# Seven PSUM banks shared by the scan and its filler instead of a fixed split into private banks and a ring of four

## The diff under test

`RS` becomes banks 1 to 7, and `SA`, `YO` ("O" and "S") draw from it too; only "Y" keeps bank 0 for itself. Within `RS` a take no longer goes round: it is given the bank whose last reader stands first in `ORDER`. For that, each take notes the place in `ORDER` of the step that will empty its bank (`EMPTIED`), which is its own step except for four kinds: scores are emptied in `ex`, `S4` in `S5`, "O" in `S2a`, "S" in `SU`. The choice is made when the program is built, by place in the order and not by time. No instruction is added, removed or moved on any engine; what changes is which bank a matmul writes, which a reader reads, and which semaphore PE waits for before a take.

```diff
     FREE = {}
     RPOS = {}
+    EMPTIED = {}
     SLAB_DONE = {}
 
-    def psum(banks, key, *free):
+    def psum(banks, key, until, *free):
-        i = RPOS.get(banks, 0)
-        RPOS[banks] = i + 1
-        b = banks[i % len(banks)]
+        if banks == RS:
+            b = min(banks, key=lambda k: EMPTIED.get(k, -1))
+        else:
+            i = RPOS.get(banks, 0)
+            RPOS[banks] = i + 1
+            b = banks[i % len(banks)]
+        EMPTIED[b] = until
...
-    RS = (3, 5, 6, 7)
-    BY, BO, BL, BS = (0,), (1,), (2,), (4,)
+    RS = tuple(range(1, 8))
+    BY = (0,)
...
+        at_step = [0]
+        place = {s: i for i, s in enumerate(ORDER)}
+
+        def reader(key):
+            kind = {"sc": "ex", "S4": "S5", "O": "S2a", "S": "SU"}.get(key[0])
+            return place[(kind,) + key[1:]] if kind else at_step[0]
 
         def take(banks, key, *free):
-            bank, was = psum(banks, key, *free)
+            bank, was = psum(banks, key, reader(key), *free)
...
-        for step in ORDER:
+        for at_step[0], step in enumerate(ORDER):
...
-                bank = take(BL, step, (S("Lt"), n + 1))
+                bank = take(RS, step, (S("Lt"), n + 1))
...
-                bank = take(BO, ("O", t, p), (S("y_o"), n + 1))
+                bank = take(RS, ("O", t, p), (S("y_o"), n + 1))
...
-                bank = take(BS, ("S", t, p), (S("SU"), n + 1))
+                bank = take(RS, ("S", t, p), (S("SU"), n + 1))
```

## The computation

```python
sc_b, sc_c, sc_x, z, xbc, dt_raw, q, gates = jnp.split(xn @ w_in, splits, axis=-1)
conv_u, sc_new = causal_depthwise_conv(sc_c * sc_x, sc_hist, sc_conv_w)
y_a = (sc_b * conv_u) @ w_sc_out                                  # branch A: short convolution
xs, bm, cm = jnp.split(silu(conv(xbc)), ...)                      # branch B: SSD scan, chunks of 128
y_ssd, ssm_new = ssd_fn(xs, dt, a, bm, cm, ssm_s0)
y_ssd = (y_ssd + ssm_d[:, None] * xs).reshape(bsz, seq, SSM_D_INNER) * jax.nn.silu(z)
y_b = group_rmsnorm(y_ssd, ssm_norm_w, SSM_GROUPS) @ w_ssm_out
scores = jnp.einsum('blhd,bmhd->bhlm', qh, mem_k) * (ATTN_HEAD_DIM ** -0.5)
probs = jax.nn.softmax(scores, axis=-1)                           # branch C: attention into 256 memory tokens
y_c = jnp.einsum('bhlm,bmhd->blhd', probs, mem_v).reshape(...) @ w_attn_o
merged = g_a * y_a + g_b * y_b + g_c * y_c
```

## Where the time went without the edit

| | |
|---|---|
| median of 3 runs | 2095.54 us (2091.86 to 2363.97) |
| the profiled execution's own time | 2092.99 us |
| its span on the slowest core, core 2 | 2091.4 us |
| spans of the 8 cores | 2080.0 to 2091.4 us |
| busy: PE, DVE, ACT, POOL | 1874.8, 997.5, 901.5, 431.9 us |

### Its profile

The page is one execution under the profiler, slowest core; times in us unless marked ns, Lnnn a source line. Parts: engine busy times, 40 slices in busy tenths (PEclk is TensorE's granted clock), DMA queues, the critical chain, the costliest instruction groups (busy, mean ns, idle before and its releaser), DMA issues.

```text
span 2091.4 us, 37228 instructions; the slowest of 8 cores (2080.0 to 2091.4 us)
## 1 busy us (share of the span) xinstructions
PE 1874.8 (90%) x12258; PEld 935.7 (45%) x12258; DVE 997.5 (48%) x2208; ACT 901.5 (43%) x2034; POOL 431.9 (21%) x570
## 2 busy tenths in 40 slices
PE   3898989868899988988999898988999988899997
PEld 2454544333444444444444444434444444454542
DVE  3347777221234786533435676724425458643212
ACT  3455654122245665413536565513426556531211
POOL 0003432000001433203310243302320153310000
PEclk9999999989999999999999999999999999999998
DMA  8866768999988877898966454587985322265543
GB/s 195 173 121 131 134 131 166 215 194 178 193 203 195 196 163 161 209 244 213 252 180 191 127 130 109 142 212 203 266 205 204 114 82 84 99 164 134 149 118 95
DMA packets 63178, 348.97 MB, mean 167 GB/s; under 512 B 7136, under 2 KB 8800, under 8 KB 36864
## 3 DMA queue, kind: packets, MB, share of 16 engines
q0 software_dynamic: 27968, 161.30, 42.6%
q1 hardware_dynamic: 35024, 185.29, 25.3%
HBM read 405.18 MB, written 69.56 MB: 227 GB/s over the span
## 4 chain that ended last, share of the span: by engine, by line
PE 68%; DMA 14%; ACT 6%; DVE 6%; issue 5%; POOL 1%; DVEq 0%; SPq 0%; ACTq 0%; POOLq 0%
PE ps L697 34%; DMA WR<-wpk 9%; PE ps L987 6%; PE ps L926 4%; PE ps L787 4%; PE ps L769 3%; PE ps L943 3%; DMA wsc<-WR 2%; DMA G<-x_sample 2%; PE ps L702 1%; PE ps L815 1%; PE ps L813 1%; ACT Ltt L1272 1%; ACT sCt L1337 1%; PE ps L866 1%
## 5 line engine op out<-in xcount | busy, mean ns | idle before, releaser
L697 PE MATMUL ps<-G,WR 128*128 128x512 bf16 (+1 forms) x4224 | 945.0, 374 | 62.8 <-ACT sCt L1337 30.0
L697 PEld LDWEIGHTS ps<-G,WR 128*128 128x128 bf16 x4224 | 403.7, 99 | 481.1 <-issue 102.4
L1862 POOL DMA_DIRECT2D WR<-wpk x115 | 63.8, 555 | 851.1 <-PE ps L702 264.8
L1467 DVE SCALAR_TENSOR_TENSOR sA<-sA,ps 128x512 f32<-128x512 f32 x96 | 66.0, 687 | 235.8 <-PE ps L943 144.6
L1461 DVE TENSOR_TENSOR HB<-sA,ps 128x512 bf16<-128x512 f32 x88 | 60.2, 688 | 238.6 <-PE ps L697 169.8
L1272 ACT ACTIVATE Ltt<-ps,nbi 128x128 bf16<-128x128 f32 x512 | 146.2, 373 | 50.8 <-PE ps L815 50.4
L987 PE MATMUL ps<-WR,HB 128*128 128x512 bf16 x704 | 156.0, 382 | 7.3 <-DMA WR<-wpk 3.1
L787 PE MATMUL ps<-WR,G 128*128 128x512 bf16 x512 | 123.2, 394 | 18.9 <-DVE HB L1467 16.7
L1381 ACT ACTIVATE sA<-ps 128x512 f32<-128x512 f32 x88 | 52.1, 597 | 173.7 <-PE ps L697 173.5
L926 PE MATMUL ps<-G,WR 128*128 128x512 bf16 x512 | 120.9, 379 | 6.0 <-DVE G L1692 4.6
L943 PE MATMUL ps<-YN,WR 128*128 128x512 bf16 x512 | 118.1, 384 | 0.0
(11 more groups left out here) (253 smaller groups left out, 2760.7 us busy)
## 6 DMA issues: line engine op xcount, KB each, us to landing
WR<-wpk POOLq DMA_DIRECT2D x73, 1024.0 KB, 11.7
WR<-wsc SPq DMA_DIRECT2D x71, 1024.0 KB, 6.2
wsc<-WR SPq DMA_DIRECT2D x27, 1024.0 KB, 10.0
WR<-wpk POOLq DMA_DIRECT2D x32, 768.0 KB, 10.1
WR<-wsc SPq DMA_DIRECT2D x32, 768.0 KB, 4.8
G<-st_ssmT POOLq DMA_DIRECT2D x12, 1024.0 KB, 12.1
sssmT<-G POOLq DMA_DIRECT2D x12, 1024.0 KB, 9.8
wsc<-WR SPq DMA_DIRECT2D x12, 768.0 KB, 6.9
```

Source lines behind the costliest of these rows:

```text
L697: ins = pe.eng.matmul(bank[:, t0:t0 + cn], w3[:, k, c0:c0 + 128], G1[:, k, t0:t0 + cn], start=k == 0, stop=k == 7)
L1467: return dve.eng.scalar_tensor_tensor(out=out, in0=in0, scalar=scalar, in1=in1, op0=op0, op1=op1)
L1862: eng.dma_start(out=WR[i % NSLOT][:, 0:n], in_=src).then_inc(loaded(i)[0], 16)
```

## On the chip

Change in run time: -1.5%.

The changed kernel takes 2062.24 us, the median of 4 runs (2059.8 to 2066.41), against 2094.05 us of the kernel before beside it: a ratio of 0.9854, with a 95% interval from 0.9829 to 0.9879. The prediction said 2060, between 2040 and 2088. In some executions the cores of one die ran at a lower clock than the others; all ratios here leave these out, the medians do not, and for e7 and e12, which had several of them, only the ratio and the trace count.

A forecast was written before the change was run, and what follows sets the result against it. PE's work plus its idle time bound the kernel, and the change could act only on idle time and clock. From 2093.0 us, minus 39 of waits, minus 10 of clock, plus 16 given back: 2060 us, range 2040 to 2088.

The forecast's parts named there:

- What bounds the kernel, and the place of the gain: PE's work plus idle time make the span; waiting less can bring at most the scans' 75.8 us of PE idle time.
- Score banks: In the scans, PE's 36.9 us of waits for ACT's exponentials to empty score banks: 33.5 go, 3.4 stay.
- Place one: A take given A2's bank, emptied by DVE's product into ub: tile 2's 2.13 us wait vanishes, tile 0 keeps 1.7.
- z banks: Projections' z bank waits: 5.0 us go in tiles 1 and 2; tile 3's 8.9 stay, SA losing 0.6 there.
- Tile 0's front: Start of tile 0's scan: SA's new wait for DVE's last s_tok bank offsets the 2.8 us of z waits; zero, 3 either way.
- O, S and SA cost nothing; seven banks add room: Leaving private banks costs nothing while DVE lags under 6 us; seven banks last near 6 us, four some 5.
- Clock: In the scans of tiles 0 to 2, six stretches at clock 0.50 behind bank waits go, 1.7 us each: 10 us.
- Rival D: The waits go, but the clock falls as before: 2070 us; chance 0.55 together with the forecast.
- What is late next: An earlier PE meets late DVE and ACT in the scans: 16 us given back, 8 at ynb and "Y".
- the end of branch A: First output projection and av wait for DVE's last products, so about 2 us returns per tile: 8 us.
- rival B: DVE becomes the bound: waits move from score banks to DVE's products, near 2084 us; chance 0.25.
- After the scan: Stages outside the scans lose nothing; if tile 0's weight loads did not follow PE, its 4 us would be lost.

The follow-up runs named there:

- e7: Changed kernel without DVE's two softmax-normalising multiplies per pair of heads; ratio 0.9825 [0.9742, 0.9907] to the kernel before.
- e12: e2 once more, in more rounds; ratio 0.9848 [0.9828, 0.9868] to the kernel before.
- e6: Changed kernel with its new banks, but PE also waits for the exponentials wherever the kernel before did; 2091.34 us, ratio 0.9979.
- e1: Changed kernel without its rule: all seven banks shared, but taken in turn; 2085.37 us, ratio 0.997 to the kernel before.
- e8: e3 without DVE's two softmax-normalising multiplies per pair of heads; 2045.65 us, ratio 0.9754 to the kernel before.
- e4: Changed kernel with tile 0's scan back on the old private banks and ring of four; 2066.22 us, ratio 0.9871 to the kernel before.
- e3: Changed kernel, but banks that DVE empties count as emptied six places later in the order; 2057.85 us, ratio 0.9845 to the kernel before.
- e11: e3 once more, in more rounds; median 2057.0 us, ratio 0.9814 [0.9797, 0.983] to the kernel before.
- e2: Changed kernel with the old private banks for SA, O and S, the rule acting only inside the old ring of four; 2066.69 us, ratio 0.9871.
- e9: Kernel before without DVE's two softmax-normalising multiplies per pair of heads; 2093.55 us, ratio 0.9998.

## Afterwards

### Why the prediction was right, and where it was not

**What bounds the kernel, and the place of the gain: right.** No engine's list of work changed, and the time went out of the scans (35.7 us of 861.8). e6 shows that the waits for the exponentials carry it.

**Score banks (33.5 us go, 3.4 stay): right on what goes, and too low on what stays.** I followed each new bank's semaphore in the old trace, with PE where it then was. The old waits went entirely, but the new banks cost 15.4 us of waits for `u`, since PE comes earlier than in the old trace. Place one in tile 0 was forecast to keep 1.7 us and keeps 1.87; in tile 2 it was to be free and waits 0.17. The long ones are at other places, and there DVE is held up: 1.92 us in the rows above, 1.72 and 2.48 in tile 1 behind DVE work of 3.60 us (the same copy) and 3.93 us (a pair of multiplies that takes 0.48 elsewhere).

**z banks (5.0 go, tile 3 stays): right.** The `z` projections wait no more; in tile 3 the 8.9 us became 9.3 on `SA`, for the same bank (0.4 more, forecast 0.6). **Tile 0's front (zero, 3 either way):** `SA` waits 7.1 us, not about 4, because PE comes 2.4 us earlier (166.56 against 168.95) while DVE is as late as before. It costs little: the idle time of tile 0's scan is 18.7 us against 19.4, and the scan is 3.9 us shorter.

**"O, S and SA cost nothing; seven banks add room": right on the cost, but the room adds nothing.** e1 shows that the room by itself is worth 0.3%, and e12 that beside the rule it is worth nothing. The prediction's own estimate, 6 us for seven takes against 5 for four, said as much. It could have gone one step further and asked of the trace how long a bank of scores is held: the 5.9 us of the earlier trace rows are as long as seven takes last.

The Trainium skill, "Perfetto Trace Analysis", section "Matmul Optimizations", advises that all 8 PSUM banks be in use. Here before and after both use 8 in the scan, and e1 and e12 show that sharing them more widely brings 0.3% and nothing; which bank is taken brings 1.5%.

**Clock (10 us): right, and somewhat low.** PE's work at 0.50 went from 42.6 to 16.1 us; half of the difference is 13. With the old waits back (e6) it is 33.9. So the clock belongs to the gain, and the traces agree in kind with the section of the Trainium skill that the prediction cites for it ("TensorE: Matmul & The Clock Gate", section "A second HAM failure mode: psum-queue depth-cycling"). Rival D is out.

**What is late next (16 us given back): the places were wrong.** This is the step that failed, together with the 3.4 us of the score banks. I put 8 us on `ynb` and "Y" (8.6 to 16); they went to 5.6 + 5.7 = 11.3. I put 8 us on the end of branch A; there 4.6 us stand as before. So of these 16 us 2.7 came, and what came back instead is `u`. The net of idle time, 39 - 16 = 23, was measured as 21.9 because a term that was too low (what stays at the new banks, 3.4 for 15.4) met a term that was too high (16 for 2.7): 19.4 forecast, 18.1 measured. That the two errors nearly cancel is luck. The mechanism is near rival B's: DVE's products end the waits. But DVE is not full (144.37 of 199.05 us in tile 2). e8, and e7 by its scans, show that some 12 us hang on its lateness.

**After the scan (nothing lost): off by some 6 us.** The stages outside the scans are 5.8 and 5.7 us longer in two executions, 3.3 to 3.8 of it in tile 0's waits for weights. My condition for a loss, that the loads do not follow a shorter scan, isn't the cause: e4 and e6 have the same 33.4 us with a scan of tile 0 as long as before, and e3 and e11 have 31.1 and 29.7 with a still shorter one. Single cores of one execution lie within 1220 and 1232 us there. What lengthens it stays open.

**The sum.** Forecast -39 - 10 + 16 = -33 us; measured -33.2 between the slowest cores' spans, and -31.8 between the medians. The parts, as means over six cores, are: idle in the scans -21.9 (forecast -23), clock -13 (-10), not placed -0.5, outside +5.8 (0). They add up to some -30. So the total came out closer than its parts.

### What to carry to other kernels

When an in-order engine waits for a buffer, ask first which buffer is held longest and by whose late reader; giving the next take the buffer whose reader comes first cost no instruction here and was worth 1.3% (e2; 1.5% in e12), where three more shared buffers by themselves were worth 0.3% (e1). To forecast such a change, move the waiting engine forward by what it saves before reading off whether the new buffer is free: read at the old times, 12 us of new waits stayed unseen. And an engine whose lateness cost nothing before (e9) can be the next limit (e8), so measure its price again after the change.

### What the runs showed of the hardware

DVE instructions stretch beside a row of POOL's own: a copy of 128x2 from 0.17 to 3.79 us, a 128x512 sum from 0.69 to 3.83. The latter, in tile 0, stands ahead of the 1.87 us wait for `u`:

```profile
224.87 3.83 DVE L1474 TENSOR_TENSOR yb<-yb,sB 128x512 f32<-128x512 f32 x1 [0.17 <-DVE yb L1474]
...
225.09 1.06 POOL L1908 TENSOR_TENSOR xddt<-HB,dsd 128x512 bf16<-128x512 bf16 x1
...
227.10 1.04 POOL L1933 TENSOR_TENSOR sB<-HB,cons 128x512 f32<-128x512 bf16 x1
...
231.12 1.24 PE L710 MATMUL ps<-G,WR 128*128 128x512 bf16 x5 [1.87 <-DVE ub L1474]
```

Over the four scans of a core, some 60 DVE instructions are more than 0.5 us longer than the median of their form, by some 82 us together (75 before the change; in e8 48 instructions, 67 us). On every core each of them overlaps a computation of POOL. The Trainium skill, "SBUF — State Buffer", section "SBUF: two separate sides", describes a pair of ports that DVE and GpSimd share as an exclusive lock: for some kinds of DVE instruction, such as one with two inputs in SBUF, whichever of the two engines starts first has the pair for its whole instruction, and the other is fully blocked. The stretched instructions above agree with the blocking: they end 0.0 and 0.6 us after the last of POOL's row (1244.39 and 1244.35; 228.70 and 228.14). Who came first they do not show as the section has it: their records begin 0.70 and 0.22 us ahead of POOL's first, and they last over three of POOL's instructions, not one. No run here moved POOL's work away, so that the waits for `u` would go with the stretching is argued and not shown. It also means that e7 and e8 took away more than two multiplies: 0.48 us a pair otherwise, but 3.93 us where they met POOL's row, so that about half of the 29.1 us by which DVE's busy time fell in e7 was such stretching.
